# Score products of two head families as two one-pass products with split keys stacked in one tile

## The diff under test

Each key tile now holds the high part of its head (float32r) in the head's 64 rows and the low part in the 64 rows that were zero. ScalarE writes the high part, VectorE then the low part, so VectorE now frees the projection's bank. For each head a new step, `QS`, makes two query tiles: `hi` with the high part of the queries in both halves, and `lo` with the low part in the head's rows and zeros in the others. The score is then `hi` times keys plus `lo` times keys, in float32r. Query tiles of fox heads lie in a part of the input tile that is no longer read, those of moba heads in the nsa heads' tiles; each holds two heads in turn. The block sums are made from both parts: a reduction over all rows, a move of each half to the other partitions, and an addition.

```diff
--- before.py
+++ after.py
@@ -201,9 +201,13 @@
         seq.append(("XT", k))
     for p in range(n_fox_tiles):
         tile(p)
+        if p >= n_fox_tiles - 2:
+            seq.append(("QS", p - n_fox_tiles + 2))
     p = n_fox_tiles
     for u in range(n_fox):
         unit(u, 0)
+        if u % NB == 0 and 1 <= u // NB < FOX_H - 1:
+            seq.append(("QS", u // NB + 1))
         if u % 6 == 0 and pieces[p]["kind"][0] != "m":
             tile(p)
             p += 1
@@ -220,6 +224,9 @@
     first, fill = p, len(pieces) - 8 - 12 - p
     for n, u in enumerate(range(n_fox, n_units)):
         unit(u, n_fox)
+        moba = u - (n_units - MOBA_H * NB)
+        if moba % NB == 0 and -NB <= moba < (MOBA_H - 1) * NB:
+            seq.append(("QS", FOX_H + moba // NB + 1))
         while p < first + (n + 1) * fill // (n_units - n_fox):
             tile(p)
             p += 1
@@ -256,7 +263,7 @@
             sc_use[it] = len(sc_use)
 
     def proj_who(key):
-        return "dve" if pieces[key[0]]["kind"] in ("fq", "nq", "mq", "sm", "y", "ss", "sw") else "act"
+        return "dve" if pieces[key[0]]["kind"] in ("fq", "fk", "nq", "mq", "mk", "sm", "y", "ss", "sw") else "act"
 
     def tp_who(it):
         if it[0] == "TR":
@@ -341,9 +348,14 @@
         hT_lo = sb(mix, "hT_lo", [P, KC, S], F32R)
         w_hi = sb(mix, "w_hi", [P, NSPLIT, 1024], F32R)
         w_lo = sb(mix, "w_lo", [P, NSPLIT, 1024], F32R)
-        xm = sb(mix, "xm", [P, NB * D])
+        whole = ExitStack()
+        xm = sb(whole, "xm", [P, NB * D])
+        whole.close()
+        xm_first = sb(mix, "xm_first", [P, 2 * S])
+        q2f = sb(mix, "q2f", [P, 4, S], F32R)
+        xm_last = sb(mix, "xm_last", [P, 2 * S])
         qT = sb(mix, "qT", [P, 3, S])
-        kT = sb(mix, "kT", [P, 6, S])
+        kT = sb(mix, "kT", [P, 6, S], F32R)
 
 
         nq2 = sb(mix, "nq2", [P, NSA_H, S], F32R)
@@ -372,6 +384,7 @@
         sm_sb = onsa[0:FOX_H + 3 * NSA_H, 0:2, :].rearrange("p a b -> p (a b)")
         gates = sb(mix, "gates", [P, NB, 3 * NSA_H])
         ksum = sb(mix, "ksum", [P, 3, 2])
+        kpart = sb(mix, "kpart", [P, 4])
         hidc = sb(mix, "hidc", [P, 4, 32])
         cmid = probT[0:FOX_H, 0, 0:S // 2].bitcast(BF16)
         hidn = prob[0:NCMP, 0, :].rearrange("p (a h) -> p a h", a=2)
@@ -389,6 +402,7 @@
         m_sb = xm[:, :].rearrange("p (k t) -> p k t", k=KC)
         w2c = m_sb[:, 1, 0:4 * HD].rearrange("p (a d) -> p a d", a=4)
         cmp_mask = m_sb[:, 0, :]
+        q_parts = [(q2f[:, :, :], FOX_H, 0), (nq2[:, :, :], MOBA_H, FOX_H)]
         kc2, vc2, probc, pcT = shared[:, 0, :], shared[:, 1, :], shared[:, 0, :], shared[:, 1, :]
         cblk = shared[:, 2:4, :].rearrange("p a (c n) -> p (a c) n", n=32)
 
...
@@ -535,9 +549,19 @@
 
             return bank[(5, 6, 7, 2, 3, 4)[k % 6]]
 
+        def query_parts(n):
+
+            where, h = q_parts[n >= FOX_H][0], n - q_parts[n >= FOX_H][2]
+            return where[:, 2 * (h % 2), :], where[:, 2 * (h % 2) + 1, :], 64 * (h % 2), h // 2
+
         def o_chunk(b, pair):
 
             return 3 + pair if b == 1 else pair
+
+        def last_score(n):
+
+            n = n - 2
+            return NB * (n + 1) if n < FOX_H else n_units - NB * (MOBA_H - 1 - (n - FOX_H))
 
         def unit_width(u):
             return P * (units[u][2] + 1)
@@ -758,7 +782,7 @@
             pool.affine_select(out=ident[:, :], in_=ident[:, :], compare_op=ALU.not_equal, fill=1.0, base=0,
                                pattern=[[-1, P]], channel_multiplier=1).then_inc(const_ready, 1)
 
-            for t in (kT[:, :, :], csplit[:, :], penalty[:, :, :], kcp[:, :], vbd[:, :]):
+            for t in (ksum[:, :, :], csplit[:, :], penalty[:, :, :], kcp[:, :], vbd[:, :]):
                 pool.memset(t, 0.0).then_inc(const_ready, 1)
 
             pool.affine_select(out=foxmask, in_=foxmask, compare_op=ALU.is_ge, fill=BIG, base=S - P,
@@ -956,12 +980,10 @@
                     act.activation(vstage[:, n % 2, :], ps[:, :], ACT.Identity, bias=bias).then_inc(done, 1)
 
                 if kind in ("fk", "mk"):
-                    if kind == "fk":
-                        act.wait_ge(const_ready, 2)
-                    else:
+                    if kind == "mk":
                         act.wait_ge(o_done, fox_values_used)
                     lower(kT[0:64, 2 * j, :])
-                    upper(kT[64:128, 2 * j + 1, :]).then_inc(proj_act, 1)
+                    upper(kT[64:128, 2 * j + 1, :]).then_inc(k_hi_done, 1)
                 elif kind in ("fv", "mv"):
                     stage_values()
                 elif kind in ("ss", "sw"):
@@ -1012,7 +1034,7 @@
                         wait_piece_used(act, a - NSPLIT)
                     act.activation(piece_split(w_hi, a), piece_raw(a), ACT.Copy).then_inc(hi_done, 1)
                 elif kind == "T" and pieces[a]["kind"] not in ("y", "o"):
-                    if proj_who((a, 0)) == "act" or pieces[a]["kind"] in ("ss", "sw"):
+                    if proj_who((a, 0)) == "act" or pieces[a]["kind"] in ("fk", "mk", "ss", "sw"):
                         empty_projection(a)
                     elif pieces[a]["kind"] == "nq":
 
@@ -1029,6 +1051,14 @@
                     act.activation(prob[0:FOX_H, 2, :], prob[0:FOX_H, 1, :], ACT.Ln, bias=1.0).then_inc(sm_act, 1)
                     wait_tp_emptied(act, it)
                     act.activation(gates[:, :, :], gates[:, :, :], ACT.Exp, scale=-1.0).then_inc(sm_gates, 1)
+                elif kind == "QS":
+                    hi, _, r0, pair = query_parts(a)
+                    wait_proj_emptied(act, "fq" if a < FOX_H else "mq", pair)
+                    if a >= 2:
+                        act.wait_ge(shifted, last_score(a))
+                    src = qT[r0:r0 + 64, pair, :]
+                    act.activation(hi[0:64, :], src, ACT.Copy)
+                    act.activation(hi[64:128, :], src, ACT.Copy).then_inc(q_hi_done, 1)
                 elif kind == "QK":
                     act.wait_ge(shifted, a + 1)
                     if a >= NSUM:
@@ -1251,6 +1281,17 @@
                     return
                 if kind == "mq":
                     dve.wait_ge(o_done, fox_values_used)
+                if kind in ("fk", "mk"):
+
+                    n = j + (0 if kind == "fk" else 3)
+                    dve.wait_ge(k_hi_done, n + 1)
+                    for at, h in ((0, 2 * j), (64, 2 * j + 1)):
+                        ins = dve.scalar_tensor_tensor(out=kT[64 - at:128 - at, h, :], in0=ps[at:at + 64, :],
+                                                       scalar=cols[at:at + 64, p:p + 1],
+                                                       in1=kT[at:at + 64, h, :].bitcast(F32), op0=ALU.add,
+                                                       op1=ALU.subtract)
+                    ins.then_inc(proj_dve, 1)
+                    return
                 if kind in ("ss", "sw"):
 
                     n = 0 if kind == "ss" else 1
@@ -1387,12 +1428,30 @@
 
                     wait_proj_emptied(dve, "mk", a)
                     for h in range(2):
-                        ins = dve.tensor_reduce(ksum[:, a, h:h + 1], kT[:, 2 * a + h, 0:MOBA_BLOCK], AX_X, ALU.add)
+                        dve.tensor_reduce(kpart[:, h:h + 1], kT[:, 2 * a + h, 0:MOBA_BLOCK].bitcast(F32), AX_X, ALU.add
+                                          ).then_inc(kpart_done, 1)
+                    dve.wait_ge(kpart_done, 4 * a + 2)
+                    for h, at in ((0, 0), (1, 64)):
+                        dve.tensor_copy(kpart[at:at + 64, 2 + h:3 + h], kpart[64 - at:128 - at, h:h + 1]
+                                        ).then_inc(kpart_done, 1)
+                    dve.wait_ge(kpart_done, 4 * a + 4)
+                    dve.wait_ge(const_ready, 2)
+                    for h, at in ((0, 0), (1, 64)):
+                        ins = dve.tensor_tensor(ksum[at:at + 64, a, h:h + 1], kpart[at:at + 64, h:h + 1],
+                                                kpart[at:at + 64, 2 + h:3 + h], ALU.add)
                     ins.then_inc(ksum_ready, 1)
                     dve.wait_ge(o_done, o_use[it] + 1)
                     dve.wait_ge(const_ready, 4)
                     dve.tensor_scalar(penalty[0:2, a, :], o_bank[o_use[it] % 2][0:2, 0:MOBA_BLOCK],
                                       QSCALE * MOBA_BLOCK * INVALID_SCORE, BIG, ALU.is_gt, ALU.mult).then_inc(o_dve, 1)
+                elif kind == "QS":
+                    hi, lo, r0, pair = query_parts(a)
+                    if a in (0, 1, FOX_H, FOX_H + 1):
+                        dve.wait_ge(const_ready, 1)
+                        dve.tensor_copy(lo[64 - r0:128 - r0, :], zeros[64 - r0:128 - r0, :])
+                    dve.wait_ge(q_hi_done, a + 1)
+                    dve.tensor_tensor(lo[r0:r0 + 64, :], qT[r0:r0 + 64, pair, :], hi[r0:r0 + 64, :].bitcast(F32),
+                                      ALU.subtract).then_inc(q_ready, 1)
                 elif kind == "QK":
```

(11 more changed lines are left out.)

## The computation

```python
def _fox_attention(q, k, v, forget_logit):
    ...
        logits = jnp.einsum('bhqd,bhkd->bhqk', q_i, k).astype(jnp.float32) * scale
        logits = logits + c_i[..., :, None] - c[:, :, None, :]
        p = _masked_softmax(logits, key_pos[None, :] <= t[:, None])
        return jnp.einsum('bhqk,bhkd->bhqd', p.astype(v.dtype), v)
...
def _moba_attention(q, k, v, slopes):
    ...
    k_mean = k_blk.mean(axis=3)
    ...
        gate = jnp.einsum('bhqd,bhnd->bhqn', q_i, k_mean).astype(jnp.float32)
    ...
        logits_past = (jnp.einsum('bhqd,bhqkd->bhqk', q_i, k_g).astype(jnp.float32) * scale
                       - slopes[None, :, None, None] * (t[None, None, :, None] - key_pos))
```

## The kernel as it stood

| what | value |
|---|---|
| time, median of 3 (lowest to highest) | 752.54 us (750.81 to 752.9) |
| profiled execution: its time, its span | 748.53 us, 746.8 us |
| TensorE busy | 690.0 us (92%), 3483 instructions |
| VectorE, ScalarE, GpSimd busy | 423.3, 360.5, 125.7 us |
| score products of fox and moba heads (L1861), busy | 36.1 us in 96 records, mean 459 ns |
| chain that ended last | TensorE 83%, VectorE 6%, DMA 5% |
| TensorE's wait for the block sums of the keys (L1390) | 0.7 us, one time |
| copy of a 128x512 bank to float32r on ScalarE, its low part on VectorE (L1051, L1409) | 0.60 us, 0.69 us |

### Profiler output for the unedited kernel

The page is one execution under the profiler, slowest core; times in us unless marked ns, Lnnn a source line. Parts: engine busy times, 40 slices in busy tenths (PEclk is TensorE's granted clock), DMA queues, the critical chain, the costliest instruction groups (busy, mean ns, idle before and its releaser), DMA issues.

```text
span 746.8 us, 10160 instructions
## 1 busy us (share of the span) xinstructions
PE 690.0 (92%) x3483; PEld 548.0 (73%) x3487; DVE 423.3 (57%) x867; ACT 360.5 (48%) x609; POOL 125.7 (17%) x155
## 2 busy tenths in 40 slices
PE   2999998999999999999999999999988999999970
PEld 1786866866868888887888788776536888887850
DVE  4513755731445565554534433453288999999945
ACT  5333554520434343343443323323355999999923
POOL 6750000000000000002201111222211222222130
PEclk9999999999999999999999999999999999999995
DMA  8695310043311130211203131454847999999385
GB/s 284 148 401 171 114 56 1 2 146 115 120 57 57 31 121 6 85 58 39 72 32 100 57 98 57 157 181 142 299 184 292 390 382 349 355 348 364 133 167 172
DMA packets 64052, 118.38 MB, mean 159 GB/s; under 512 B 10539, under 2 KB 40334, under 8 KB 64004
## 3 DMA queue, kind: packets, MB, share of 16 engines
q1 hardware_dynamic: 55232, 95.20, 37.0%
q0 software_dynamic: 8032, 20.42, 8.6%
q10 hardware_dynamic: 740, 2.15, 0.7%
HBM read 105.73 MB, written 19.92 MB: 168 GB/s over the span
## 4 chain that ended last, share of the span: by engine, by line
PE 83%; DVE 6%; DMA 5%; issue 3%; ACT 2%; POOL 0%; DVEq 0%; SPq 0%; POOLq 0%; ACTq 0%
PE bank L1755 21%; PE bank L1757 20%; PE bank L1756 20%; PE bank L1888 5%; PE bank L1861 3%; PE bank L1876 3%; DMA x<-y_dram 3%; PE bank L1968 2%; PE bank L2082 2%; PE bank L1897 1%; DMA xm<-in_x 1%; PE bank L1856 1%; PE bank L1915 1%; PE bank L1857 1%; DMA xg<-h_dram,ids 1%
## 5 line engine op out<-in xcount | busy, mean ns | idle before, releaser
L1755 PE MATMUL bank<-hT_hi,w_hi 128*128 128x512 f32 (+1 forms) x384 | 154.1, 401 | 0.7 <-DVE w_lo L1368 0.5
L1368 DVE TENSOR_TENSOR w_lo<-raw,w_hi 128x1024 fp32r<-128x1024 f32 (+2 forms) x68 | 81.3, 1196 | 122.5 <-ACT w_hi L1013 122.4
L1757 PE MATMUL bank<-hT_hi,w_lo 128*128 128x512 f32 (+1 forms) x384 | 150.4, 392 | 0.0
L1756 PE MATMUL bank<-hT_lo,w_hi 128*128 128x512 f32 (+1 forms) x384 | 150.2, 391 | 0.0
L1013 ACT ACTIVATE w_hi<-raw 128x1024 fp32r<-128x1024 f32 (+2 forms) x68 | 67.2, 989 | 45.1 <-PE bank L1757 37.5
L1755 PEld LDWEIGHTS bank<-hT_hi,w_hi 128*128 128x128 f32 (+1 forms) x384 | 71.9, 187 | 17.0 <-DVE w_lo L1368 0.9
L1757 PEld LDWEIGHTS bank<-hT_hi,w_lo 128*128 128x128 f32 (+1 forms) x384 | 71.6, 187 | 16.4
L1756 PEld LDWEIGHTS bank<-hT_lo,w_hi 128*128 128x128 f32 (+1 forms) x384 | 71.8, 187 | 14.6
L1037 ACT ACTIVATE prob<-prob,negmax 128x128 f32<-128x128 f32 (+1 forms) x80 | 44.9, 561 | 67.9 <-DVE negmax L1327 67.5
L1327 DVE CUSTOM_DVE_ANT_0 prob<-bank,master 128x128 f32<-128x128 f32 (+1 forms) x80 | 39.0, 489 | 61.9 <-PE bank L1857 22.7
L811 POOL TENSOR_SCALAR master<-dist 128x512 f32<-128x512 f32 x10 | 14.9, 1492 | 310.0 <-DVE negmax L1327 310.0
(11 more groups left out here) (336 smaller groups left out, 1351.2 us busy)
## 6 DMA issues: line engine op xcount, KB each, us to landing
raw<-in_w_in SPq DMA_DIRECT2D x22, 1024.0 KB, 6.8
raw_c<-in_w_exp_down SPq DMA_DIRECT2D x10, 512.0 KB, 7.6
raw<-in_w_exp_gate SPq DMA_DIRECT2D x9, 512.0 KB, 6.1
raw<-in_w_exp_up SPq DMA_DIRECT2D x9, 512.0 KB, 11.8
y_dram<-zeros POOLq DMA_DIRECT2D x16, 256.0 KB, 7.0
over_dram<-zeros POOLq DMA_DIRECT2D x16, 256.0 KB, 11.0
raw<-in_cmp_w SPq DMA_DIRECT2D x4, 1024.0 KB, 5.2
raw<-in_w_out SPq DMA_DIRECT2D x4, 1024.0 KB, 5.1
```

Source lines behind the costliest of these rows:

```text
L1368: dve.tensor_tensor(piece_split(w_lo, a), piece_raw(a), piece_split(w_hi, a).bitcast(F32), ALU.subtract).then_inc(lo_done, 1)
L1755: pe.matmul(out_, a_hi, b_hi, start=start, stop=False)
L1756: pe.matmul(out_, a_hi, b_lo, start=False, stop=False)
L1757: return pe.matmul(out_, a_lo, b_hi, start=False, stop=stop)
```

## Measured

Slower: a run takes 1.8% more time than it did.

The changed kernel takes 765.26 us, the median of four runs (763.95 to 766.32), against 751.82 us before (of its four runs; the 752.54 us ahead of the prediction are the median of the first three): a ratio of 1.0184, with a 95% interval from 1.0161 to 1.0208. It is 13.4 us slower, where 744.5 us was predicted.

The account below looks back on a forecast made before the run. TensorE was taken to bound the kernel where the change acts. A saving of 12.5 us, less 2.8 for fox waits and 1.5 for block sums, gave about 8 us: 744.5 us, range 740.5 to 748.5 us.

Parts of the forecast that it names:

- TensorE bounds the kernel there, so what leaves its queue leaves the end: Fox stretch and moba units: TensorE busy 13.87 of 14 and 24.79 of 26 us, so removed work shortens the kernel.
- Two one-pass products take half the time of the float32 product, except at 128 keys: Scores: a head saves 0.47 us at 512 keys, 0.35 at 384, 0.24 at 256, none at 128; 12.5 us overall.
- The block sums cost 1.5 us in all: Three moba block sums: their halves must be moved between partitions and added, which may cost 1.5 us.
- 2.5 to 3 us of the fox heads' saving turn into waits: Dense fox stretch: VectorE some 0.7 us fuller per head, almost no slack left, 2.5 to 3 us of 6.2 lost.
- The way to the other side: Twelve heads, three block sums: late split queries and keys, waits about 1 us each, clock falls, about 755 us; slower 0.02.

## Afterwards

### Why the prediction was wrong

**Main cause.** A gain of 8 us was predicted, and the kernel lost 13.4. The change made VectorE empty the moba key tiles, and with that put the block sums of each tile behind the emptying of the next one in VectorE's queue. TensorE waited 4.6 us before each of two block-sum products, and its granted clock, 1.00 in the 43 us before, fell to 0.50 (1.2 GHz) for 16.6 of the 32 us from the first of them on. From the first product of the compression of the nsa keys to the first nsa score the kernel took 75.1 us and not 59.0. With the sums made before the next tile is emptied, and nothing else altered, the kernel took 746.61 us and not 765.26; with the sums left late and only TensorE's idleness filled by products that are thrown away, it took 755.69 us. So about 9 us are the waits (TensorE waited 9.2 us in the trace) and 7 to 10 us the clock, the lower figure from the compression stretch alone (75.1 to 67.8 us). The Trainium skill, "TensorE: Matmul & The Clock Gate", section "HAM oscillation — how this bites in real kernels", describes the same for a kernel that waits for DMA: the engine falls back to the cold clock in the wait, and the next group of products starts cold. The trace agrees for these two waits, with VectorE in the place of the DMA: behind the first, which ended at 208.1 us, the products run at 0.50 from 208 to 220 us.

**Point by point.**

- *TensorE bounds the kernel there, so what leaves its queue leaves the end.* True only where no wait is made. TensorE was busy 24.79 of 26 us among the moba units before, and there it held: from the first nsa score to the last moba score with a block penalty the changed kernel takes 191.4 us against 196.1.
- *Two one-pass products take half the time of the float32 product, except at 128 keys.* The direction was right; the term was too large. The medians of the six moba heads, from start to start, both kernels at clock 1.00, are 0.91 us before and 0.55 after at 512 keys, 0.67 and 0.40 at 384, 0.43 and 0.28 at 256, and 0.22 and 0.21 at 128, where no gain was expected. That saves 0.8 us a head where 1.05 had been forecast, and 4.8 us for the family where 6.2 had been; the stretch became 4.7 us shorter. The forecast for 512 keys rested on one pair of an nsa head that took 0.46 us, while five of the eight such pairs in the kernel before took 0.54 to 0.55 us.
- *The block sums cost 1.5 us in all.* **This is the step that failed.** The added work was counted as a somewhat longer chain, and it is small: two copies and two additions, 0.65 us for each tile. What was not looked at is where it stands in VectorE's in-order queue, and what the item ahead of it in that queue would now be waiting for. The price was 16.1 us in the compression, waits and clock together, and the clock had been put at nothing in the sum.
- *2.5 to 3 us of the fox heads' saving turn into waits.* This term was too small, for two reasons. In the changed kernel the waits did grow by that much: in the fox stretch TensorE waited 7.4 us for VectorE's shifts and copies and ScalarE's exponentials and copies, against about 4.4 us before. But the three longest were followed by products at half clock, 24 us at the half in the stretch against 4 before, and that was left out of the sum. With these waits filled by products that are thrown away, the clock stayed at 1.00 and the stretch took 67.3 us where the changed kernel took 75.3, so the clock cost 8.0 us. And at the full clock the waits are longer: TensorE's idle time and the thrown-away products make 9.7 us there against 5.1 of idle time before, a growth of 4.6 us that is about what the shorter products save, and the 67.3 us are only 0.9 us under the 68.2 of the kernel before. With fox heads put back on float32 products and the block sums in order the kernel took 744.97 us, against 746.61 us with both families changed: the fox half brings no gain that can be measured.
- *The way to the other side was waits of 1 us at every head with the clock falling after them, 755 us.* The kind of loss was named, but spread evenly. It came in two waits of 4.6 us and three of 2.0 to 3.2 us, and it was larger: 765.26 us.

**How far each part is shown.** That the order of the block sums is the main cause is shown by a run that alters nothing else, and its division into wait and clock, roughly, by a second. For the fox stretch the causes are shown in the profiles: making the first query parts earlier cut the first wait from 3.2 to 0.5 and 1.0 us, and filling the waits held the clock at 1.00 and shortened the stretch from 71.9 to 67.3 us. In the medians these two runs gained 2.1 and 3.3 us, with overlapping intervals. What stays open is where the repaired kernels gain on the kernel before (4.9 us in the medians with the sums first, 6.5 us with the fox heads put back as well): among the nsa and moba units they save 3.1 to 4.7 us in the profiles, in the compression they still lose 3.2 to 3.3 us, and the part behind the last moba unit, which no run changes, differs by up to 4 us from profile to profile.

### What to carry to other kernels

When a change hands the emptying of a bank to another engine, walk down that engine's queue: every item behind the new one now also waits for what the new one waits for, and an item that another engine needs early belongs ahead of it. Price a new wait of TensorE twice, once for itself and once for the products at half clock that may follow it; at the block sums of this kernel the two were about equal. Products that are thrown away in the wait tell the two apart in one run.

### What was not expected of the hardware

The same waits did not bring the same clock. In the fox stretch the changed kernel, the one with the block sums made first and the one whose waits for the sums were filled have the same instructions and waits of the same length (3.2, about 2.0 and 2.1 us), but their profiles show a mean clock of 0.84, 0.88 and 0.95 there, or 24, 17 and 7 us at the half, and lengths of 75.3, 71.9 and 69.0 us. In the last one the wait of 3.2 us was followed by no fall at all, while in the kernel before a wait of 1.5 us that ended at 113.0 us was followed by 4 us at a mean clock of 0.57. Stretches of 5 us of TensorE around the wait of 3.2 us, in the kernel whose waits for the sums were filled:

```profile
95.00:100.00 5.00, 1.83 (x11) 1.00 0.10 33
100.00:105.00 5.00, 4.80 (x36) 1.00 0.00 0
```

and in the kernel with the sums made first:

```profile
95.00:100.00 5.00, 1.85 (x10) 0.80 0.02 9
100.00:105.00 5.00, 5.00 (x24) 0.52 0.00 0
...
200.00:205.00 5.00, 4.55 (x33) 0.88 0.47 162
205.00:210.00 5.00, 5.00 (x14) 0.50 0.00 0
```

The last two rows are a second surprise. The clock also fell near 204 us, in the midst of 32 products of only 32 columns and behind a wait of no more than 0.65 us; in the kernel before the same products ran at 1.00. It did so in all four kernels with the sums made first, and the compression of each is 3.2 to 3.3 us longer than in the kernel before, about half of the 7 us at the half clock. What sets it off there was not tried.
